# A stick-breaking loop whose triangle sums run over a rounded softplus and its rest

## The chip, the cores and the metric

One NeuronCore of a Trainium2 chip runs the whole program. The metric is device time in microseconds of one execution; the median of several runs counts. The engines have their own queues, each in order: TensorE (PE, with weight loads as PEld), VectorE (DVE), ScalarE (ACT), GpSimd (POOL), and SyncE (SP), which issues the DMAs. They meet by semaphores.

## What is computed

Two blocks of two layers each over 512 tokens and 1024 features: a state-space mixer, stick-breaking attention with its feed-forward layers, then a second block. The change touches the stick-breaking attention alone. Its core in the reference, for one block of queries:

```python
log_keep = jnp.where(visible, jax.nn.log_sigmoid(-logits), 0.0)
later = lax.cumsum(log_keep, axis=3, reverse=True) - log_keep
log_w = jnp.where(visible, jax.nn.log_sigmoid(logits) + later, -jnp.inf)
w = jnp.exp(log_w).astype(v.dtype)
outs.append(jnp.einsum('bhts,bshd->bthd', w, v[:, :t1]))
```

Since log_sigmoid(-z) is minus softplus(z), a weight is exp(z minus the sum of softplus over this key and all keys after it, up to the query). There are 16 heads of 64 features over 528 tokens (16 of them meta tokens).

## The kernel before

All heads are worked in pairs (e = 0, 1), eight pairs j, and each pair in three units u, u % 3 = 0, 1, 2: blocks of keys against their visible queries, laid side by side as 432, 416 and 512 columns on 128 partitions (keys on partitions). So there are 24 units (SBU), and a group of three is a pair of heads. Scores z lie in PSUM (PC, PS[0] or PS[1]: one bank for each unit of a group and head).

For a unit the engines do this, for both heads each:
- TensorE, `sb_scores`: z = kT q (L959) and a large negative number on hidden places through a bf16 matmul (L963).
- VectorE, `sb_softplus`: A = min(z, 17) from PSUM (L2130).
- ScalarE, `sb_softplus`: exp (L1525) and ln(1 + x) (L1529) in place in A.
- VectorE, `sb_keep`: SP = max(z, A), the softplus (L2135).
- GpSimd, `sb_later`: sums of SP over blocks of later keys into U, in units 0 and 1 of a group: additions and copies (L2480 to L2488).
- TensorE, `sb_sums`: adds to z in PSUM minus the sum within the block, as a triangle of minus ones times SP (L999), and minus the sums of the later blocks, as a matrix of minus ones times U (L1003 to L1009), all through `add` (L995), in f32; a matmul in f32 stands in the trace as two records.
- ScalarE, `sb_weights`: W = exp(z) (L1534).
- TensorE, `sb_outputs`: the output of the pair in PD (L1025). After the third unit ScalarE rounds the output (`sb_high`, L1538) and VectorE takes its rest (`sb_low`, L2140), for the projection `wo` that follows.

The order on each queue is written out. TensorE: scores 0 and 1, then for each u the sums of u, the scores of u + 2, the outputs of u - 1. Scores of u + 2 wait for the weights of u - 1, whose bank they take. ScalarE: softplus 0 and 1, then weights of u, softplus of u + 2. VectorE: minima of 0 and 1, keeps of 0 and 1, then for each u from 2 on the minima of u, the keeps of u, and after a group the rest of the pair before. GpSimd: for each pair the U sums of unit 0 and of unit 1; ahead of the loop it takes the rests of weights for `wo` (L2395).

A "rounded" operand (r32, fp32r in the trace) is f32 cut to fewer bits; a matmul of rounded operands stands in the trace as one record. Elsewhere in the kernel a product of two f32 matrices is made of three such matmuls (`three`, L705 to L707), over a rounded part and its rest.

Of the kernel before, what the change touches and what calls it, by code (L numbers as in the profile page):

```python
# [16 lines left out]
ALU = mybir.AluOpType  # L17
AX = mybir.AxisListType

P = 128  # L20
D = 1024
# [3 lines left out]
L = META + S  # L25
# [152 lines left out]
SBU = 3 * SBH // 2  # L178
SBW = 1360
# [45 lines left out]
def build(nc, x_in, stream, down, params_in, tables_in, out):  # L225
    ctx = ExitStack()
    with ctx:
# [16 lines left out]
        def sem(name):  # L244
            if name not in sems:
                sems[name] = ctx.enter_context(nc.semaphore(name))
            return sems[name]
# [4 lines left out]
        uT, uT_at = sb_at("uT", [P, KD, L])  # L252
# [7 lines left out]
        arena, arena_at = sb_at("arena", [P, ARENA])  # L260
# [6 lines left out]
        def prm(name, rows=P):  # L267
            at, n = PARAMS[name]
            return par[0:rows, at:at + n]
# [29 lines left out]
        def r32(ap, first=None):  # L299

            for at, cols, t in rounded[ap.tensor.name]:
                if at == first or first is None and at <= ap.offset < at + cols:
                    return bass.AP(tensor=t, offset=ap.offset - at if at else ap.offset,
                                   ap=((cols, P),) + tuple(ap.ap)[1:])

        def split(ap, first=None):

            return r32(ap, first).bitcast(F32)
# [35 lines left out]
        ident, ones = prm("ident"), prm("ones")  # L344
# [61 lines left out]
        def signal(eng, *what):  # L406

            eng.drain()  # L408
            for s in what:
                eng.sem_inc(s, 1)  # L410
# [62 lines left out]
        def decays(e):  # L473
# [3 lines left out]
        sbm = carve([("kT", 8, L), ("qT", 8, L), ("v", 5, D), ("W", 2, SBW), ("A", 2, SBW), ("SP", 2, SBW),  # L477
                     ("U", 2, 816)])

        def sb_zone(u):  # L480

            return [slice(0, 432), slice(432, 848), slice(848, 1360)][u % 3]
# [89 lines left out]
        def _(sp):  # L572
# [62 lines left out]
            for stage, n in STREAM:  # L635
                load_stage(stage, n, 1 if stage == "ssd" else 0)
                if stage in ("ev_z", "eout"):
                    for t in range(0, 1) if stage == "ev_z" else range(1, 4):
                        at = TABLES["decay"][0] + 2 * S * t
                        if t:  # L640
                            sp.wait_ge(sem("rt_x"), 3 * t)
                        else:
                            sp.wait_ge(h_upd, H_BASE["even"] + KD)
                        sp.dma_start(ev["decay"].rearrange("p a b -> p (a b)"), tables_in[:, at:at + 2 * S]
                                     ).then_inc(sem("decay_in"), 16)
                if stage == "od_vw":

                    sp.wait_ge(sem("pad2"), 1)
                    for which, (raw, moved) in enumerate((("kc", 1), ("vc", 1), ("ks", 0), ("kw", 0))):
                        sp.wait_ge(sem("odk_full"), 2 * which + 2)  # L650
                        for gg in range(NG):
                            src = odr[raw][DH * (gg % 2):DH * (gg % 2) + DH, gg // 2, :]
                            if moved:
                                dst = od["A2"][:, which, gg, :, :].rearrange("p j c -> p (j c)")
                                w = CB + 2
                                sp.dma_start(dst[0:DH, :], src).then_inc(sem("dup"), 16)
                                sp.dma_start(dst[DH:P, 0:15 * w], src[:, w:16 * w]).then_inc(sem("dup"), 16)
                                sp.dma_start(dst[DH:P, 15 * w:15 * w + CB], src[:, 1:1 + CB]).then_inc(sem("dup"), 16)
                            else:
                                dst = od["ksd" if raw == "ks" else "kwd"][:, gg, :]  # L660
                                sp.dma_start(dst[0:DH, :], src).then_inc(sem("dup"), 16)
                                sp.dma_start(dst[DH:P, :], src).then_inc(sem("dup"), 16)
                if stage == "od_z":
                    sp.wait_ge(sem("dup"), 16 * 10 * NG)
                    at, n = TABLES["cmp_bias"]
                    sp.dma_start(od["cmp_bias"].rearrange("p a b -> p (a b)"), tables_in[:, at:at + n]
                                 ).then_inc(sem("cmp_in"), 16)
            for k in range(0, KD, 2):
                sp.wait_ge(sem("out_full"), k + 2)
                sp.dma_start(out.rearrange("p (k l) -> p k l", k=KD)[:, k:k + 2, :], uv[:, k:k + 2, :]).then_inc(stored, 16)  # L670
# [5 lines left out]
        def _(pe):  # L676
# [267 lines left out]
                    last = nc.tensor.transpose(tile_of("vt", t)[0:n, k * P:(k + 1) * P], vT[:, k, at:at + n], ident)  # L944
                last.then_inc(ps_full, 1)
            project_units("sbq", 4, uT[:, :, SKIP:], uh[:, :, SKIP:])
            pe.wait_ge(sem("masks_full"), 1)
            pe.wait_ge(sem("qkv_full"), 3)
            neg_tri, neg_ones = prm("neg_tri"), prm("neg_ones")

# [41 lines left out]
            def sb_sums(u):  # L992

                def add(e, a, w, rhs):
                    return mm(sb_z(u, e)[:, a:a + rhs.shape[1]], w, rhs, start=False, stop=True, skip_group_check=True)  # L995

                for e in range(2):
                    pe.wait_ge(sem("sp_full2"), 2 * u + e + 1)
                    add(e, 0, neg_tri, sbm["SP"][:, e, sb_zone(u)])  # L999
                for e in range(2):  # L1000
                    if u % 3 == 0:
                        pe.wait_ge(sem("later"), 4 * (u // 3) + e + 1)
                        add(e, 400, neg_ones, sbm["SP"][:, e, 416:432])  # L1003
                        last = add(e, 128, neg_ones, sbm["U"][:, e, 0:144])
                    elif u % 3 == 1:
                        last = add(e, 128, neg_ones, sbm["U"][:, e, 144:416])
                    else:
                        pe.wait_ge(sem("later"), 4 * (u // 3) + e + 3)
                        last = add(e, 112, neg_ones, sbm["U"][:, e, 416:816])  # L1009
                    last.then_inc(sem("c_full"), 1)  # L1010
# [703 lines left out]
        def _(dve):  # L1714
# [401 lines left out]

            V.tensor_copy(ident_b[:, :], ident)
            V.tensor_copy(hidden_b[:, :], prm("hidden"))
            signal(dve, sem("masks_full"))
            inverse("sb", L)  # L2120
            scaled("sbv", 8, vT, L, done=sem("vT_full"), then=lambda j: gained_rest(2 + j // 2) if j % 2 else None)
            scaled("sbk", 8, sbm["kT"], L, done=sem("qkv_full"), then=lambda j: gained_rest(6 + j // 2) if j % 2 else None)
# [4 lines left out]
            def sb_softplus(u):  # L2127
                for e in range(2):
                    dve.wait_ge(sem("z_full"), 2 * u + e + 1)
                    V.tensor_scalar(sbm["A"][:, e, sb_zone(u)], sb_z(u, e), TOP, None, ALU.min).then_inc(sem("z_top"), 1)  # L2130

            def sb_keep(u):
                for e in range(2):
                    dve.wait_ge(sem("l_full"), 2 * u + e + 1)
                    V.tensor_tensor(sbm["SP"][:, e, sb_zone(u)], sb_z(u, e), sbm["A"][:, e, sb_zone(u)], ALU.max  # L2135
                                    ).then_inc(sem("sp_full2"), 1)

            def sb_low(j):
                dve.wait_ge(sem("oT_high"), j + 1)
                V.tensor_tensor(r32(ol[:, j, :], 0), sb_out(j), split(oh[:, j, :], 0), ALU.subtract  # L2140
                                ).then_inc(sem("oT_full"), 1)

            for u in range(2):
                sb_softplus(u)
            for u in range(2):
                sb_keep(u)
            for u in range(2, SBU):
                sb_softplus(u)
                sb_keep(u)
                if u % 3 == 2 and u >= 5:  # L2150
                    sb_low(u // 3 - 1)
            sb_low(SBH // 2 - 1)
            residual("wo", "ffn1", h1, uT, uh)
            ffn_dve(1)
# [144 lines left out]
                   then=lambda j: positions() if j == 4 else None)  # L2299
            V.memset(od["Vbd"][:, :, :], 0.0)  # L2300
            signal(dve, sem("vbd_zero"))
            dve.wait_ge(sem("cmp_in"), 16)

            def odd_x(n):

# [82 lines left out]
        def _(pool):  # L2388
# [84 lines left out]
            def sb_later(j, e, zone):  # L2473

                sp_, u_ = sbm["SP"][:, e, :], sbm["U"][:, e, :]
                pool.wait_ge(sem("sp_full2"), 6 * j + 2 * zone + e + 1)
                if zone == 0:
                    if j:
                        pool.wait_ge(sem("later"), 4 * j)
                    G.tensor_tensor(u_[:, 128:144], sp_[:, 400:416], sp_[:, 416:432], ALU.add)  # L2480
                    G.tensor_copy(u_[:, 0:128], sp_[:, 272:400])
                    G.tensor_copy(u_[:, 144:272], sp_[:, 0:128])
                    pool.drain()
                    G.tensor_tensor(u_[:, 272:416], sp_[:, 128:272], u_[:, 0:144], ALU.add).then_inc(sem("later"), 1)
                else:
                    G.tensor_copy(u_[:, 416:544], sp_[:, 432:560])
                    pool.wait_ge(sem("later"), 4 * j + e + 1)
                    G.tensor_tensor(u_[:, 544:816], sp_[:, 560:832], u_[:, 144:416], ALU.add).then_inc(sem("later"), 1)  # L2488

            for j in range(SBH // 2):  # L2490
                for zone in range(2):
                    for e in range(2):
                        sb_later(j, e, zone)
            rests("wo", "eout", skip=HS, units=HS)

            for n in range(len(MIX)):
# [181 lines left out]
```

## Time and profile before

| what | us |
|---|---|
| median of 3 runs (2367.15 to 2372.08) | 2370.17 |
| the profiled execution | 2371.59 |
| its span, first to last instruction | 2369.8 |
| TensorE matmul busy in it | 2244.4 (95%) |
| VectorE busy | 1242.4 (52%) |
| GpSimd busy | 987.7 (42%) |
| ScalarE busy | 920.8 (39%) |

The mean granted clock of TensorE is 0.977 of full speed. Busy shares are means over stages with different limits; what a change in one stage does is read from that stage. The chain of waits follows the work that ended last back in time; the timeline lists instructions in order, those of one line merged (x2 is two of them), with the idle time ahead of them and who ended it.

### The profile page before, as it was taken

The page shows a single profiled execution, that of the slowest core. Times are in us where ns is not written, and L with a number is a line of the kernel's source. Part 1 is how long each engine was busy: PE and PEld are TensorE (multiplying, and loading weights), DVE is VectorE, ACT ScalarE, POOL GpSimd, SP SyncE. Part 2 cuts the span into 40 slices and gives each one's busy share as a digit, 9 for nine tenths or more (in the row PEclk, how much of TensorE's full clock was granted, in tenths as well). Part 3 has the DMA queues.
Part 4 walks back from the last instruction along what each step waited for, and adds up shares of the span by engine and source line. Part 5 has one row for each costly group of instructions (what it writes and reads, how often), then busy time and mean ns, then how long its engine had stood idle before and what let it go on. Part 6 is the DMA issues. An engine that isn't in the chain of part 4 may idle for free.

```text
span 2369.8 us, 38520 instructions
## 1 busy us (share of the span) xinstructions
PE 2244.4 (95%) x15932; PEld 1958.7 (83%) x15932; DVE 1242.4 (52%) x1862; ACT 920.8 (39%) x1468; POOL 987.7 (42%) x908
## 2 busy tenths in 40 slices
PE   8999999889999999999998999999999899997997
PEld 7888888789999999975698989977785478885666
DVE  7676776878527634334378617732113551115663
ACT  4464645533223332346432313332223531225761
POOL 4444354445545530032244555544343243434751
PEclk9999999999999999999999999999999999998998
DMA  4211121122222232210022232222222022531100
GB/s 164 83 58 66 60 72 56 53 72 90 74 97 91 83 103 90 79 64 1 13 77 73 84 104 89 91 92 91 75 98 80 19 71 72 148 121 37 37 2 36
DMA packets 29372, 175.59 MB, mean 74 GB/s; under 512 B 3984, under 2 KB 4496, under 8 KB 12304
## 3 DMA queue, kind: packets, MB, share of 16 engines
q1 hardware_dynamic: 29200, 173.14, 21.0%
q8 instruction: 126, 2.06, 0.4%
q14 instruction: 46, 0.38, 0.1%
HBM read 166.71 MB, written 2.10 MB: 71 GB/s over the span
## 4 chain that ended last, share of the span: by engine, by line
PE 76%; DVE 13%; ACT 4%; DVEq 3%; issue 2%; POOL 1%; DMA 0%; SPq 0%; ACTq 0%; POOLq 0%
PE PS L705 19%; PE PS L706 19%; PE PS L707 19%; DVE arena L1865 3%; PE PS L995 2%; PE PC L1245 2%; PE PS L1225 1%; PE PD L1263 1%; DVE arena L2089 1%; DVEq L408 1%; PE PD L1025 1%; PE PD L705 1%; PE PD L706 1%; PE PD L707 1%; PE PC L995 1%
## 5 line engine op out<-in xcount | busy, mean ns | idle before, releaser
L707 PE MATMUL PS<-arena_r,ring_r 128*128 128x264 f32 (+2 forms) x3536 | 1083.9, 307 | 0.0
L2395 POOL TENSOR_TENSOR ring_r<-ring,arena_r 128x512 fp32r<-128x512 f32 (+1 forms) x456 | 597.8, 1342 | 854.6 <-ACT arena_r L1349 854.6
L707 PEld LDWEIGHTS PS<-arena_r,ring_r 128*128 128x128 f32 x3536 | 672.1, 190 | 30.7
L705 PE MATMUL PS<-arena_r,arena_r 128*128 128x264 f32 (+2 forms) x2160 | 654.9, 303 | 18.1 <-DVE arena_r L2056 5.2
L706 PE MATMUL PS<-arena_r,arena_r 128*128 128x264 f32 (+2 forms) x2160 | 648.6, 300 | 0.0
L705 PE MATMUL PS<-arena_r 128*128 128x264 f32 (+3 forms) x1568 | 494.4, 315 | 10.5 <-ACT arena L1504 3.7
L705 PEld LDWEIGHTS PS<-arena_r,arena_r 128*128 128x128 f32 x2160 | 410.9, 190 | 41.1 <-issue 14.6
L1349 ACT ACTIVATE arena_r<-ring 128x2048 fp32r<-128x2048 f32 (+1 forms) x146 | 262.3, 1796 | 458.2 <-PE PS L707 419.2
L706 PE MATMUL PS<-uT_r,arena_r 128*128 128x264 f32 (+2 forms) x1376 | 436.0, 317 | 0.0
L706 PEld LDWEIGHTS PS<-arena_r,arena_r 128*128 128x128 f32 x2160 | 411.3, 190 | 13.4 <-issue 0.7
L705 PEld LDWEIGHTS PS<-arena_r 128*128 128x128 f32 x1568 | 298.9, 191 | 33.1 <-ACT arena L1504 4.1
L706 PEld LDWEIGHTS PS<-uT_r,arena_r 128*128 128x128 f32 x1376 | 262.4, 191 | 17.4 <-issue 0.5
L2404 POOL TENSOR_TENSOR ring_r<-ring,arena_r 128x512 fp32r<-128x512 f32 x128 | 184.9, 1473 | 176.4 <-ACT arena_r L1349 175.6
L2023 DVE TENSOR_TENSOR hT<-hT,PS 128x512 f32<-128x512 f32 (+2 forms) x56 | 38.8, 693 | 239.7 <-PE PS L707 239.4
L2089 DVE SCALAR_TENSOR_TENSOR arena<-arena,par 128x528 f32<-128x528 f32 (+1 forms) x176 | 155.2, 882 | 13.1
L1771 DVE TENSOR_TENSOR arena<-PS,sd 128x512 f32<-128x512 f32 (+1 forms) x48 | 33.3, 695 | 238.5 <-PE PS L707 238.2
L1478 ACT ACTIVATE arena<-PS 128x528 f32<-128x528 f32 (+1 forms) x76 | 46.1, 606 | 257.0 <-PE PS L707 256.7
L2086 DVE TENSOR_SCALAR arena<-arena,par 128x528 f32<-128x528 f32 (+1 forms) x88 | 78.0, 887 | 69.5 <-ACTq L408 65.1
L2538 POOL TENSOR_SCALAR arena<-arena 128x128 f32<-128x128 f32 (+3 forms) x128 | 77.5, 621 | 81.3 <-DVE arena L2355 80.8
L707 PE MATMUL PD<-arena_r,ring_r 128*128 128x264 f32 x320 | 92.7, 290 | 0.0
L1684 ACT ACTIVATE arena<-arena 128x128 f32<-128x128 f32 (+3 forms) x128 | 71.1, 556 | 35.7 <-DVEq L408 31.3
L1865 DVE SCALAR_TENSOR_TENSOR arena<-arena,par 128x528 f32<-128x528 f32 x72 | 79.3, 1101 | 5.9 <-issue 0.5
(372 smaller groups left out, 3059.3 us busy)
## 6 DMA issues: line engine op xcount, KB each, us to landing
ring<-stream SPq DMA_DIRECT2D x130, 1024.0 KB, 4.8
ring<-down SPq DMA_DIRECT2D x32, 704.0 KB, 4.1
hT<-x_in SPq DMA_DIRECT2D x4, 528.0 KB, 7.2
arena<-tables SPq DMA_DIRECT2D x4, 512.0 KB, 4.0
arena<-arena SPq DMA_DIRECT2D x16, 128.0 KB, 2.4
out<-uT SPq DMA_DIRECT2D x4, 512.0 KB, 2.8
par<-params SPq DMA_DIRECT2D x1, 1634.5 KB, 13.8
arena<-arena SPq DMA_DIRECT2D x8, 136.0 KB, 3.1
```

The source lines that it names most:

```text
L705: mm(out_, r32(ah), r32(bh), start=start, stop=False)
L706: mm(out_, r32(ah), r32(b), start=False, stop=False)
L707: return mm(out_, r32(a), r32(bh), start=False, stop=stop)
L995: return mm(sb_z(u, e)[:, a:a + rhs.shape[1]], w, rhs, start=False, stop=True, skip_group_check=True)
L1349: A(r32(high_slot(h)[:, 0:width]), raw_slot(h)[:, 0:width], ACT.Copy).then_inc(sem("high_full"), 1)
L1684: A(x, x, ACT.Exp, bias=od["nm"][:, n % 4, i:i + 1], scale=-1.0, accum_out=od["rs"][:, n % 4, i:i + 1])
L1865: last = V.scalar_tensor_tensor(cv, raw[:, k:k + L], w(k), cv, ALU.mult, ALU.add)
L2086: V.tensor_scalar(out_, ffn[raw][:, 0:width], w(0), b, ALU.mult, ALU.add)
L2089: last = V.scalar_tensor_tensor(out_, ffn[raw][:, k:k + width], w(k), out_, ALU.mult, ALU.add)
L2395: last = G.tensor_tensor(r32(low[:, cut]), raw[:, cut], split(high[:, cut]), ALU.subtract)
L2404: last = G.tensor_tensor(r32(low[:, cut]), raw[:, cut], split(high[:, cut]), ALU.subtract)
L2538: last = G.tensor_scalar(x, x, od["rs"][:, n % 4, i:i + 1], od["gates"][:, 6 * t + 3 * e + 1 + b, a:a + 1], ALU.mult, ALU.mult)
```

## The change

The triangle's product with SP becomes two products of rounded operands. GpSimd rounds SP into sp_high (a product with two factors of one, `sb_rounded`), for all three units of a group, ahead of the U sums of that unit. VectorE takes the rest SP minus sp_high into sp_low (`sb_rest`): of unit 0 after the keeps of units 0 and 1, then at the start of each step u the rest of u - 1, ahead of the minima of u, and the last at the end. TensorE multiplies the rounded triangle with sp_high of both heads, then with sp_low of both, in place of one f32 product for each head. The triangle is copied once, by VectorE, into a rounded place (tri_r). The U sums stay as they are. Two semaphores fall away: masks_full, which TensorE awaited ahead of the loop, and cmp_in, whose transfer now counts on loaded_b.

```diff
--- before.py
+++ after.py
@@ -476,6 +476,11 @@
 
         sbm = carve([("kT", 8, L), ("qT", 8, L), ("v", 5, D), ("W", 2, SBW), ("A", 2, SBW), ("SP", 2, SBW),
                      ("U", 2, 816)])
+
+        SPL = sum(n * w for n, w in ((8, L), (8, L), (5, D), (2, 3 * SBW), (2, 816)))
+        sp_high = uT[:, :, :].rearrange("p k l -> p (k l)")[:, 0:2 * SBW].rearrange("p (e c) -> p e c", e=2)
+        sp_low = arena[:, SPL:SPL + 2 * SBW].rearrange("p (e c) -> p e c", e=2)
+        tri_r = arena[:, SPL + 2 * SBW:SPL + 2 * SBW + P]
 
         def sb_zone(u):
 
@@ -664,7 +669,7 @@
                     sp.wait_ge(sem("dup"), 16 * 10 * NG)
                     at, n = TABLES["cmp_bias"]
                     sp.dma_start(od["cmp_bias"].rearrange("p a b -> p (a b)"), tables_in[:, at:at + n]
-                                 ).then_inc(sem("cmp_in"), 16)
+                                 ).then_inc(sem("loaded_b"), 16)
             for k in range(0, KD, 2):
                 sp.wait_ge(sem("out_full"), k + 2)
                 sp.dma_start(out.rearrange("p (k l) -> p k l", k=KD)[:, k:k + 2, :], uv[:, k:k + 2, :]).then_inc(stored, 16)
@@ -944,7 +949,6 @@
                     last = nc.tensor.transpose(tile_of("vt", t)[0:n, k * P:(k + 1) * P], vT[:, k, at:at + n], ident)
                 last.then_inc(ps_full, 1)
             project_units("sbq", 4, uT[:, :, SKIP:], uh[:, :, SKIP:])
-            pe.wait_ge(sem("masks_full"), 1)
             pe.wait_ge(sem("qkv_full"), 3)
             neg_tri, neg_ones = prm("neg_tri"), prm("neg_ones")
 
@@ -995,8 +999,11 @@
                     return mm(sb_z(u, e)[:, a:a + rhs.shape[1]], w, rhs, start=False, stop=True, skip_group_check=True)
 
                 for e in range(2):
-                    pe.wait_ge(sem("sp_full2"), 2 * u + e + 1)
-                    add(e, 0, neg_tri, sbm["SP"][:, e, sb_zone(u)])
+                    pe.wait_ge(sem("sp_high"), 2 * u + e + 1)
+                    add(e, 0, r32(tri_r), r32(sp_high[:, e, sb_zone(u)]))
+                for e in range(2):
+                    pe.wait_ge(sem("sp_low"), 2 * u + e + 1)
+                    add(e, 0, r32(tri_r), r32(sp_low[:, e, sb_zone(u)]))
                 for e in range(2):
                     if u % 3 == 0:
                         pe.wait_ge(sem("later"), 4 * (u // 3) + e + 1)
@@ -2116,7 +2123,6 @@
 
             V.tensor_copy(ident_b[:, :], ident)
             V.tensor_copy(hidden_b[:, :], prm("hidden"))
-            signal(dve, sem("masks_full"))
             inverse("sb", L)
             scaled("sbv", 8, vT, L, done=sem("vT_full"), then=lambda j: gained_rest(2 + j // 2) if j % 2 else None)
             scaled("sbk", 8, sbm["kT"], L, done=sem("qkv_full"), then=lambda j: gained_rest(6 + j // 2) if j % 2 else None)
@@ -2135,6 +2141,14 @@
                     V.tensor_tensor(sbm["SP"][:, e, sb_zone(u)], sb_z(u, e), sbm["A"][:, e, sb_zone(u)], ALU.max
                                     ).then_inc(sem("sp_full2"), 1)
 
+            V.tensor_copy(r32(tri_r), prm("neg_tri"))
+
+            def sb_rest(u):
+                for e in range(2):
+                    dve.wait_ge(sem("sp_high"), 2 * u + e + 1)
+                    V.tensor_tensor(r32(sp_low[:, e, sb_zone(u)]), sbm["SP"][:, e, sb_zone(u)],
+                                    split(sp_high[:, e, sb_zone(u)]), ALU.subtract).then_inc(sem("sp_low"), 1)
+
             def sb_low(j):
                 dve.wait_ge(sem("oT_high"), j + 1)
                 V.tensor_tensor(r32(ol[:, j, :], 0), sb_out(j), split(oh[:, j, :], 0), ALU.subtract
@@ -2142,13 +2156,16 @@
 
             for u in range(2):
                 sb_softplus(u)
-            for u in range(2):
-                sb_keep(u)
+            sb_keep(0)
+            sb_keep(1)
+            sb_rest(0)
             for u in range(2, SBU):
+                sb_rest(u - 1)
                 sb_softplus(u)
                 sb_keep(u)
                 if u % 3 == 2 and u >= 5:
                     sb_low(u // 3 - 1)
+            sb_rest(SBU - 1)
             sb_low(SBH // 2 - 1)
             residual("wo", "ffn1", h1, uT, uh)
             ffn_dve(1)
@@ -2299,7 +2316,7 @@
                    then=lambda j: positions() if j == 4 else None)
             V.memset(od["Vbd"][:, :, :], 0.0)
             signal(dve, sem("vbd_zero"))
-            dve.wait_ge(sem("cmp_in"), 16)
+            dve.wait_ge(sem("loaded_b"), 32)
 
             def odd_x(n):
 
@@ -2487,10 +2504,19 @@
                     pool.wait_ge(sem("later"), 4 * j + e + 1)
                     G.tensor_tensor(u_[:, 544:816], sp_[:, 560:832], u_[:, 144:416], ALU.add).then_inc(sem("later"), 1)
 
+            def sb_rounded(u):
+
+                for e in range(2):
+                    pool.wait_ge(sem("sp_full2"), 2 * u + e + 1)
+                    G.tensor_scalar(r32(sp_high[:, e, sb_zone(u)]), sbm["SP"][:, e, sb_zone(u)], prm("ones")[:, 0:1],
+                                    prm("ones")[:, 0:1], ALU.mult, ALU.mult).then_inc(sem("sp_high"), 1)
+
             for j in range(SBH // 2):
                 for zone in range(2):
+                    sb_rounded(3 * j + zone)
                     for e in range(2):
                         sb_later(j, e, zone)
+                sb_rounded(3 * j + 2)
             rests("wo", "eout", skip=HS, units=HS)
 
             for n in range(len(MIX)):
```

## Rows read from the trace of the kernel before

**Rows 1.** Timeline (start, us; length; [idle before, releaser]): GpSimd and VectorE, loop's beginning
```profile
1034.18 4.96 POOL L2395 TENSOR_TENSOR ring_r<-ring,arena_r 128x512 fp32r<-128x512 f32 x4 [6.38 <-ACT arena_r L1349]
...
1039.08 0.24 POOL L2480 TENSOR_TENSOR arena<-arena 128x16 f32<-128x16 f32 x1
...
1041.21 0.49 POOL L2484 TENSOR_TENSOR arena<-arena 128x144 f32<-128x144 f32 x1
...
1034.59 1.12 DVE L2130 TENSOR_SCALAR arena<-PC 128x432 f32<-128x432 f32 x2 [1.71 <-PE PC L963]
...
1038.68 1.09 DVE L2135 TENSOR_TENSOR arena<-PS,arena 128x416 f32<-128x416 f32 x2 [0.65 <-ACT arena L1529]
...
1044.44 1.29 DVE L2130 TENSOR_SCALAR arena<-PS 128x512 f32<-128x512 f32 x2 [4.67 <-PE PS L963]
```

**Rows 2.** Timeline: VectorE's last minimum pair and TensorE's last output matmuls
```profile
1151.84 1.29 DVE L2130 TENSOR_SCALAR arena<-PS 128x512 f32<-128x512 f32 x2 [1.54 <-PE PS L963]
...
1160.63 1.87 PE L1025 MATMUL PD<-arena 128*64 128x400 f32 x12
```

**Rows 3.** By stage: us, then busy us (instructions) of five engines, clock, DMA
```profile
1060.00:1085.00 25.00, 25.00 (x142) 13.62 (x140) 12.66 (x22) 16.43 (x32) 6.13 (x20) 1.00 0.00 1
```

**Rows 4.** Chain of waits, one piece and its return a group later
```profile
1065.74 3.26 PE PS L995 x8
...
1081.11 3.26 PE PS L995 x8
```

**Rows 5.** Timeline of three units: VectorE's pairs, GpSimd's first operation
```profile
1074.98 1.29 DVE L2130 TENSOR_SCALAR arena<-PS 128x512 f32<-128x512 f32 x2 [1.54 <-PE PS L963]
...
1077.49 1.29 DVE L2135 TENSOR_TENSOR arena<-PS,arena 128x512 f32<-128x512 f32 x2 [1.22 <-ACT arena L1529]
...
1078.69 0.70 DVE L2140 TENSOR_TENSOR arena_r<-PD,arena_r 128x528 fp32r<-128x528 f32 x1
...
1079.96 1.12 DVE L2130 TENSOR_SCALAR arena<-PC 128x432 f32<-128x432 f32 x2 [0.57 <-PE PC L963]
...
1082.17 1.12 DVE L2135 TENSOR_TENSOR arena<-PC,arena 128x432 f32<-128x432 f32 x2 [1.08 <-ACT arena L1529]
...
1082.86 0.22 POOL L2480 TENSOR_TENSOR arena<-arena 128x16 f32<-128x16 f32 x1 [7.89 <-DVE arena L2135]
...
1085.58 1.09 DVE L2130 TENSOR_SCALAR arena<-PS 128x416 f32<-128x416 f32 x2 [2.29 <-PE PS L963]
...
1088.38 0.29 POOL L2486 COPY arena<-arena 128x128 f32<-128x128 f32 x1 [2.92 <-DVE arena L2135]
```

**Rows 6.** Timeline: rounded matmuls of 512 columns
```profile
1907.20 0.40 PE L705 MATMUL PS<-arena_r,arena_r 128*128 128x512 f32 x1
...
1907.43 0.39 PE L706 MATMUL PS<-arena_r,arena_r 128*128 128x512 f32 x1
```

**Rows 7.** Timeline: GpSimd's two-factor product, and VectorE's subtraction beside it
```profile
2194.14 1.52 POOL L2538 TENSOR_SCALAR arena<-arena 128x512 f32<-128x512 f32 x2 [1.81 <-DVE arena L2355]
...
2210.43 0.66 DVE L2378 TENSOR_TENSOR arena_r<-sq,arena_r 128x512 fp32r<-128x512 f32 x1
...
2210.61 1.44 POOL L2538 TENSOR_SCALAR arena<-arena 128x256 f32<-128x256 f32 x2 [0.53 <-DVE arena L2355]
...
2268.66 2.17 POOL L2538 TENSOR_SCALAR arena<-arena 128x256 f32<-128x256 f32 x4 [3.41 <-DVE arena L2355]
```

**Rows 8.** By line: duration ns min/median/max: VectorE's rounded subtraction
```profile
L2056 DVE TENSOR_TENSOR arena_r<-sq,arena_r x16: 694/702/709, 510.5 to 1258.2; 128x528 fp32r<-128x528 f32 x8, 128x514 fp32r<-128x514 f32 x8
...
L2100 DVE TENSOR_TENSOR arena_r<-arena,arena_r x44: 695/1623/1646, 508.2 to 1546.3; 128x528 fp32r<-128x528 f32 x22, 128x514 fp32r<-128x514 f32 x22
```

**Rows 9.** By stage: TensorE's granted clock (columns as Rows 3)
```profile
1036.00:1040.00 4.00, 1.72 (x4) 0.67 (x4) 3.13 (x6) 3.09 (x7) 3.85 (x7) 1.00 0.01 2
...
1044.00:1046.00 2.00, 2.00 (x7) 1.16 (x6) 1.29 (x2) 0.83 (x2) 0.00 (x0) 0.50 0.00 0
...
2180.00:2200.00 20.00, 15.35 (x167) 11.42 (x167) 12.01 (x37) 14.82 (x32) 13.48 (x20) 1.00 0.01 2
```

## The prediction

> **What bounds the kernel now.** I read the busy shares by stage first, to place the change, then the chain of waits inside the stage, then the timeline of single units, and last the prices of the operations that come in. The stick-breaking loop runs from 1034.6 us, where VectorE takes its first minimum [rows 1], to 1162.5 us, where the last output matmuls end (1160.63 + 1.87) [rows 2]: 128 of 2369.8 us. It holds 24 units, in groups of three (432, 416 and 512 columns for each of two heads). In the middle of it TensorE is busy 25.00 of 25.00 us at a granted clock of 1.00, VectorE 12.66, ScalarE 16.43, GpSimd 6.13 [rows 3]. The chain of waits in this stretch is TensorE alone; the same piece returns after one group, at 1065.74 and 1081.11: 15.37 us a group [rows 4]. The timeline shows the other engines waiting: ahead of its minimum VectorE sits idle for 0.57, 2.29 and 1.54 us in the three units, each time for TensorE's mask matmul (L963) [rows 5], in all 4.40 us of 15.37. So TensorE's sums are the bound, and every engine beside it has some slack.
>
> **What the change takes from TensorE.** The triangle's f32 matmul goes in two records; a unit of 512 columns with its 400-column U sum takes 3.26 us for eight records [rows 4], so 3.26 / (4 × 912) = 0.89 ns a column and record, 1.79 ns for an f32 matmul. A rounded pass of 512 columns starts 0.23 us after the one before it [rows 6], 0.45 ns a column; two products, high and rest, are 0.90. The group has 2 × 1360 triangle columns, so 2720 × 0.89 ns = 2.4 us less: 13.0 instead of 15.4. If TensorE stayed the bound this would be the whole story. The rest of the work is to see whether it does.
>
> **What it adds, and where that stands in VectorE's queue.** Each softplus is rounded by GpSimd (two a unit) and VectorE takes the rest of both. In VectorE's order the rest of unit u stands behind the keep of u and ahead of the minimum of u+1, and it waits for GpSimd. So a ring comes into being that isn't there now: minimum(u), exp, ln, keep(u), rounding(u), rest(u), minimum(u+1). Behind the waiting rest stand the minimum of the next unit, and behind that ScalarE's exp and ln of it. Two units no longer overlap on this ring, whatever TensorE does. Its length per unit:
> - From the minimum to GpSimd's first operation: 2.90 us for 432 columns (1079.96 to 1082.86) and 2.80 for 416 (1085.58 to 1088.38) [rows 5]. For 512 the keep starts 2.51 after the minimum; at 432 GpSimd started 0.69 after its keep, 0.09 more than half the pair's 1.12 plus the overlap; at 512 that is about 0.78: 3.29.
> - Rounding. The trace has no rounded product on GpSimd. The same two-factor product in f32 takes 1.52 us for two of 512 and 2.17 for four of 256 [rows 7]: 0.76 and 0.54 each, so 0.69 and 0.68 for 432 and 416 columns. Bounds: the plain copy, 0.29 for 128 columns [rows 5], with the same slope 0.49 to 0.56; and GpSimd's rounded subtraction, four of 512 in 4.96 us [rows 1], 1.24, by columns 1.0 to 1.24. I take the product, since it is the same operation. Two of them end at 4.28, 4.16 and 4.81.
> - The rests. VectorE's rounded subtraction from SBUF takes 0.702 us for 514 to 528 columns at the median [rows 8], which is what its keeps take for their columns, so a pair takes 1.12, 1.09 and 1.29 [rows 5]. But the same form at L2100, in a stage where GpSimd is at work, has a median of 1.62 us [rows 8]. And where VectorE's subtraction (2210.43 for 0.66) ran into GpSimd's product, two products of 256 took 1.44 instead of half of 2.17, 1.09 [rows 7]: 0.35 us late, about what was left of the subtraction. A keep, which reads PSUM and one SBUF operand, was not slowed beside GpSimd's subtractions at 1038.68 [rows 1]. So I let a rest and a GpSimd operation exclude each other. The second rounding follows the first at once, so the first rest, which has its input by then, stands still until both are over, and one short GpSimd operation (0.22 or 0.29 [rows 5]) slips in between the rests in the first two units.
> - Sums: 4.28 + 1.12 + 0.22 = 5.62; 4.16 + 1.09 + 0.25 = 5.50; 4.81 + 1.29 = 6.10 (the subtraction of L2140, which ended 4.41 after its minimum [rows 5], is hidden under the roundings). Less 0.08 each for the overlap of neighbours: 16.95 us a group.
>
> The Trainium skill, page "SBUF — State Buffer", section "SBUF: two separate sides", says it as a rule: VectorE and GpSimd share a port pair, an instruction holds it to its end, and a VectorE operation with two SBUF inputs blocks against a GpSimd operation that reads SBUF. It speaks against putting the rest beside the rounding; by this rule the time is that of the forecast, without it that of the first rival. The trace agrees in the 0.35 us above.
>
> **The sum.** From the minimum of unit 2 (1044.44 [rows 1]) to that of unit 23 (1151.84 [rows 2]) are seven groups: 7 × 16.95 = 118.65 against 107.40 now: +11.2. *Head:* GpSimd is busy with weight rests until 1039.1 [rows 1], the first keeps are long done, and the roundings of unit 0 go ahead of the U sums there: 1039.08 + 1.38 = 1040.46; the U work that now ends at 1041.70 takes 2.62 and lets two rests in (1.1): 1044.2; then unit 1's roundings to 1045.5 and rests to 1046.9, which the minimum of unit 2 waits for: +2.5 (without exclusion +1.0). *Tail:* now 10.66 us from the last minimum to the end of the last outputs [rows 2]. Then: rests end 6.10, low product and U sums (0.2 + 1.33) 7.65, outputs 22 and 23 (1.87, the second held by ScalarE's weights) about 9.6: −1.0. In all +12.7 us. TensorE's own 2.4 us a group buys nothing any more, as it waits on the ring; nor do the weights: ScalarE does them after ln, at some 2.7 to 4 us of the ring, where it is idle.
>
> *At nothing:* the wait for the masks falls away (long satisfied), the bias load's semaphore is another for the same transfer, and the copy of the triangle lies in VectorE's idle 1.71 us ahead of its first minimum [rows 1]; should it slip, it costs its few tenths once. sp_high lies in uT and sp_low in the arena, both unused in this loop.
>
> The profiled execution took 2371.59 us for a span of 2369.8; the median of the three runs is 2370.17, 1.4 below. So 2371.6 + 12.7 = 2384.3 for such an execution, and 2383 for the median. The bound for same is 0.2%, 4.7 us, about what a measurement of this kernel can tell from no change.
>
> **The rivals.**
> 1. *No exclusion; the rests run beside the second rounding.* Then a unit takes 2.90 + 1.38 + 0.09 + 0.60 − 0.08 = 4.89; 4.75; and 5.63 (here L2140 is in the way): 15.27, as good as 15.37 now: 7 × −0.10, +1.0, −1.1: −0.8, 2369.4. Should the rounding also cost only as much as the copy (0.49), it is 14.5 a group: −6.1 + 0.6 − 1.1 = −6.6: 2363.6, faster. This mechanism decides from the point where the ring is shorter than 15.37. For it: GpSimd and VectorE have separate queues, and the shortest of L2100, 0.70 [rows 8], shows that not each one is held. Against it: the median of that line, and the 0.35. Chance 0.27, a third of it faster.
> 2. *TensorE stays the bound*, because the ring is not closed as I read it: 7 × −2.4 and about −1 for the ends: 2352. It needs units that overlap on VectorE, against the order of its queue. Chance 0.05, faster.
> 3. *The rounding costs GpSimd what its rounded subtraction costs.* Ring 6.36 + 6.2 + 7.06 = 19.6: 7 × 4.2 + 4 − 1 = +32: 2402. For it: only rounded outputs of that price stand in the trace. Against it: the price there is that of two inputs. Chance 0.06.
> 4. *TensorE's clock falls*, since it now idles some 4 us of 17. In the head TensorE was busy for 1.72 of the 4 us from 1036, and from 1044 to 1046 it was granted 0.50 [rows 9], the lower level of 1.2 GHz. At that level all through, a group takes about 26 us: +76, 2446. Against it: at 2180 to 2200 TensorE was busy 15.35 of 20, 77% as here, at 1.00 [rows 9]; and the ring doesn't pass through TensorE, which has 2 to 4 us to spare on it. Chance 0.07.
>
> **How the numbers follow.** The forecast (exclusion, product's price) has 0.55: 2383, from 2374 (the rounding at the copy's price: 15.75 a group, 2.7 + 2 − 1) to 2392 (a GpSimd operation slipped in ahead of each rest, 24 × 0.25, and a head at half clock, +2 to 3). Range 8 in 10: the forecast and the whole first rival, 0.82: 2363 to 2392; rivals 2, 3 and 4 are left out. Faster: 0.09 + 0.05 = 0.14. Same: the other two thirds of rival 1, 0.18. Slower: 0.55 + 0.06 + 0.07 = 0.68.
>
> **What would show it.** In the profile after: four triangle records a unit on TensorE, as many as now, that take half the time; TensorE busy about 13 of 17 us in the middle of the loop; VectorE's minimum no longer waiting for L963 but standing right behind the rest, and the rest waiting for GpSimd; minimum to minimum 5.5, 5.4 and 6.0 us; the second rounding with no pause behind the first, and rests and GpSimd operations that don't overlap. A minimum that still waits for TensorE would make the forecast wrong, and so would a rounding of 1.2 or 0.5 us.

## The result: slower by 0.4%

| | median us | runs | ratio to before (95% interval) |
|---|---|---|---|
| before | 2370.11 | 6 | |
| after | 2379.38 | 6 | 1.0040 (1.0023 to 1.0058) |
| after, a second time | 2378.51 | 12 | 1.0051 (1.0033 to 1.0068), before 2370.45 in 23 runs |

The kernel became 8 to 9 us slower by the medians (9 to 12 by the ratios), where +12.7 was forecast. Here and below medians and ratios go by the fast runs alone (two slow ones, 3082.58 us in e4 and 5183.77 us in e7, are left out), and a ratio is taken over all of these runs, so it is not the quotient of the two medians. The profiled execution of after took 2374.16 us, span 2372.4, only 2.6 us above that of before, but its loop is 11.8 us longer: it runs from VectorE's first minimum at 1026.72 to the end of the last outputs at 1166.42, 139.7 us, against 127.9 [rows 1, 2]. In that execution the loop simply began 7.9 us earlier. The code ahead of it differs only by the copy of the triangle and the two semaphores, and the lead is won far ahead of the change: VectorE's instruction at 446.33 us of before stands at 439.26 in after, 7.07 us earlier; from 260 to 280 us TensorE's granted clock was 0.83 in before and 1.00 in after. Over the twelve profiles of this case the first minimum moves between 1025.2 and 1034.6 us. So below, kernels are compared by their medians, and in the traces by the loop alone.

The profile after, by stage, where before had 25.00, 12.66, 16.43 and 6.13 us of TensorE, VectorE, ScalarE and GpSimd in 25 [rows 3]:

```profile
1060.00:1085.00 25.00, 22.02 (x135) 12.87 (x136) 17.83 (x30) 13.56 (x28) 14.57 (x29) 1.00 0.00 1
1085.00:1110.00 25.00, 23.42 (x131) 13.56 (x130) 16.88 (x28) 15.21 (x31) 15.60 (x28) 0.86 0.00 1
```

TensorE now has pauses, and in the second stretch its granted clock is 0.86. The chain of waits of after, where before showed nothing but TensorE in this loop [rows 4]:

```profile
1055.43 0.65 DVE arena_r L2149
1056.08 0.61 DVE arena L2136
1056.71 1.23 ACT arena L1532 x2
1058.49 1.29 DVE arena L2141 x2
1059.78 0.61 DVE arena_r L2154
1060.40 1.55 DVE arena_r L2149 x2
...
1071.77 0.65 DVE arena_r L2149
1072.42 0.61 DVE arena L2136
```

TensorE is gone from it here. (It comes back at 1085.91 us for some 9 us, where the clock dips, and in the tail.) Rest (L2149), minimum (L2136), exp (L1532), keep (L2141), rest: the ring of the forecast; the group returns after 16.34 us (1055.43 to 1071.77). The same stretch on VectorE, start and length, and in brackets the idle time ahead and who ended it:

```profile
1072.34 1.27 DVE L2136 TENSOR_SCALAR arena<-PS 128x512 f32<-128x512 f32 x2
1074.83 1.29 DVE L2141 TENSOR_TENSOR arena<-PS,arena 128x512 f32<-128x512 f32 x2 [1.21 <-ACT arena L1536]
...
1076.65 1.63 DVE L2149 TENSOR_TENSOR arena_r<-arena,uT_r 128x512 fp32r<-128x512 f32 x2
1078.20 1.11 DVE L2136 TENSOR_SCALAR arena<-PC 128x432 f32<-128x432 f32 x2
1080.39 1.12 DVE L2141 TENSOR_TENSOR arena<-PC,arena 128x432 f32<-128x432 f32 x2 [1.08 <-ACT arena L1536]
1081.84 0.66 DVE L2149 TENSOR_TENSOR arena_r<-arena,uT_r 128x432 fp32r<-128x432 f32 x1 [0.32 <-POOL uT_r L2511]
1082.94 0.61 DVE L2149 TENSOR_TENSOR arena_r<-arena,uT_r 128x432 fp32r<-128x432 f32 x1 [0.44 <-POOL uT_r L2511]
1083.48 1.07 DVE L2136 TENSOR_SCALAR arena<-PS 128x416 f32<-128x416 f32 x2
```

No minimum waits for TensorE in this stretch (0.57, 2.29 and 1.54 us before, [rows 5]); each stands right behind a rest, and the rests wait for GpSimd. From unit 3 on a single minimum of the loop still waits for TensorE, 0.51 us at 1089.26, during the dip of the clock. The units take 5.86 us (512) and 5.28 (432), and 5.19 (416) in the groups without a dip. GpSimd in the same stretch:

```profile
1075.62 1.51 POOL L2511 TENSOR_SCALAR uT_r<-arena,par 128x512 fp32r<-128x512 f32 x2 [1.62 <-DVE arena L2141]
1081.10 1.81 POOL L2511 TENSOR_SCALAR uT_r<-arena,par 128x432 fp32r<-128x432 f32 x2 [3.96 <-DVE arena L2141]
1082.88 0.21 POOL L2497 TENSOR_TENSOR arena<-arena 128x16 f32<-128x16 f32 x1
```

Two roundings of 512 take 1.51 us, as forecast from the f32 product [rows 7]. Two of 432 take 1.81, more than two of 512, since the first rest (1081.84) runs in the middle of them. Each for itself:

```profile
1081.10 0.70 POOL L2511 TENSOR_SCALAR uT_r<-arena,par 128x432 fp32r<-128x432 f32 x1 [3.96 <-DVE arena L2141]
...
1081.78 1.12 POOL L2511 TENSOR_SCALAR uT_r<-arena,par 128x432 fp32r<-128x432 f32 x1
```

### The profile page after: what moved, and what is told of

The parts are those of the page before. It is cut to its first block, busy times and chain, and to the rows that moved or that the text cites. A ratio compares the mean times of both kernels' runs of the same rounds, so it can differ in the third digit from the quotient of the medians.

```text
span 2372.4 us, 38615 instructions
## 1 busy us (share of the span) xinstructions
PE 2234.9 (94%) x15932; PEld 1954.3 (82%) x15932; DVE 1272.5 (54%) x1911; ACT 918.9 (39%) x1468; POOL 1033.4 (44%) x956
## 4 chain that ended last, share of the span: by engine, by line
PE 68%; DVE 15%; ACT 5%; POOL 4%; issue 4%; DVEq 3%; POOLq 1%; SPq 0%; DMA 0%; ACTq 0%
PE PS L710 18%; PE PS L711 18%; PE PS L712 18%; DVE arena L1872 3%; POOL ring_r L2412 2%; PE PC L1252 2%; PE PS L1232 1%; PE PD L1270 1%; DVE arena L2096 1%; DVEq L408 1%; ACT arena L1532 1%; PE PD L710 1%; PE PD L711 1%; PE PD L712 1%; PE PS L1094 1%
```

## The experiments

The loop of each kernel, from the traces: first minimum, end of the last outputs, their difference, and the time of a group where no clock dip lies in it. Medians are of the runs, with the ratio to before and its interval.

| kernel | first, end | loop us | group us | median us | ratio |
|---|---|---|---|---|---|
| before | 1034.59, 1162.50 | 127.9 | 15.37 | 2370.1 to 2370.7 | |
| after | 1026.72, 1166.42 | 139.7 | 16.33 | 2379.38 | 1.0040 (1.0023 to 1.0058) |
| e11 after again | 1026.76, 1164.56 | 137.8 | 16.33 | 2378.51 | 1.0051 (1.0033 to 1.0068) |
| e2 f32 sums back | 1032.43, 1170.98 | 138.6 | 16.35 | 2379.30 | 1.0047 (1.0028 to 1.0065) |
| e9 scores first | 1033.85, 1173.64 | 139.8 | 16.34 | 2378.15 | 1.0036 (1.0022 to 1.0051) |
| e1 minimum first | 1032.83, 1167.62 | 134.8 | 15.77 | 2372.45 | 1.0022 (1.0005 to 1.0039) |
| e7 both orders | 1027.12, 1138.92 | 111.8 | 12.91 | 2350.17 | 0.9925 (0.9904 to 0.9945) |
| e8 both orders, copy | 1027.21, 1138.81 | 111.6 | 12.91 | 2342.88 | 0.9902 (0.9880 to 0.9923) |
| e10 before, scores first | 1028.89, 1154.77 | 125.9 | 15.00 | 2367.21 | 0.9989 (0.9975 to 1.0004) |
| e4 copy | 1033.87, 1163.49 | 129.6 | 15.15 | 2370.44 | 1.0007 (0.9989 to 1.0025) |
| e5 ScalarE rounds | 1025.22, 1155.06 | 129.8 | 15.06 | 2365.43 | 0.9989 (0.9975 to 1.0004) |
| e6 ScalarE rounds, minimum first | 1025.50, 1154.78 | 129.3 | 15.42 | 2368.64 | 1.0007 (0.9991 to 1.0022) |

**Does TensorE count at all? (e2)** TensorE takes the f32 product of the softplus again and waits for neither rounding nor rest; GpSimd and VectorE do their new work as in the changed kernel.

```diff
-                    pe.wait_ge(sem("sp_high"), 2 * u + e + 1)
-                    add(e, 0, r32(tri_r), r32(sp_high[:, e, sb_zone(u)]))
-                for e in range(2):
-                    pe.wait_ge(sem("sp_low"), 2 * u + e + 1)
-                    add(e, 0, r32(tri_r), r32(sp_low[:, e, sb_zone(u)]))
+                    pe.wait_ge(sem("sp_full2"), 2 * u + e + 1)
+                    add(e, 0, neg_tri, sbm["SP"][:, e, sb_zone(u)])
```

> TensorE takes the triangle's f32 product with the softplus again, as before the change, and waits for the keeps alone; GpSimd's rounding and VectorE's rests are done as in the changed kernel, and read by nobody. Theory A (the ring on VectorE sets the time): nothing is lost with TensorE's saving; groups stay at 16.3 us, 2375 to 2381, the head and the tail perhaps 2 us shorter since the sums don't wait for the rests. Theory B (TensorE and its waits set the time): with its waits for roundings and rests gone the loop is back at 15.4 us a group, 2368 to 2372; if its work alone counted, 8 x 2.4 us more than the changed kernel, 2398.

2379.3 us, groups of 16.35: nothing lost with the whole saving on TensorE taken away, and nothing won with its waits gone. Theory B falls. VectorE's timeline of this kernel shows the ring as in after (5.28 us from minimum to minimum):

```profile
1067.61 1.11 DVE L2133 TENSOR_SCALAR arena<-PC 128x432 f32<-128x432 f32 x2
...
1072.35 0.61 DVE L2146 TENSOR_TENSOR arena_r<-arena,uT_r 128x432 fp32r<-128x432 f32 x1 [0.45 <-POOL uT_r L2508]
1072.89 1.08 DVE L2133 TENSOR_SCALAR arena<-PS 128x416 f32<-128x416 f32 x2
```

**Opening the ring on VectorE (e1).**

```diff
-                sb_rest(u - 1)
                 sb_softplus(u)
+                sb_rest(u - 1)
                 sb_keep(u)
```

> VectorE takes the minimum of unit u+1 ahead of the rest of unit u; everything else is the changed kernel. Theory A (the ring minimum, exp, ln, keep, rounding, rest, next minimum, closed by the order of VectorE's queue, sets the time): the ring opens, groups fall from 16.34 us to 13.0 (TensorE bound) to 14.2 (two units of latency, about 9.4 us), 7 x 2.1 to 3.3 less than the changed kernel: 2356 to 2366. Theory B (the order is innocent: TensorE's new waits for two roundings and two rests in each unit, and its clock that falls while it idles, set the time): within 4 us of the changed kernel, 2375 to 2384.

2372.45 us and groups of 15.77: 7 us less than the changed kernel, so the order matters, but outside both ranges (Theory A's 2356 to 2366 is missed by 6), and not below before. The chain of waits of this kernel names what I had left out:

```profile
1084.08 1.12 DVE arena L2136 x2
1085.20 1.21 DVE arena_r L2149 x2
...
1086.46 1.84 PE PS L999 x5
1088.30 1.00 PE PS L963 x8
1089.30 0.19 PE PS L967 x2
...
1089.51 1.09 DVE arena L2136 x2
```

Minima of one unit, rests of the unit before, low products and U sums of that unit on TensorE, scores of a later unit (L963, L967), its minima: 1.12 + 1.21 + 1.84 + 1.00 + 0.19 and some gaps, 5.43 us for one unit. It is a second ring, closed by TensorE's queue, in which the scores stand behind the sums; 5.43 + 5.17 + 5.17 = 15.77 us a group. The theory was changed to two rings (A2), and tested by the order of TensorE, with VectorE's and alone.

```diff
-                sb_sums(u)
                 if u + 2 < SBU:
                     sb_scores(u + 2)
+                sb_sums(u)
```

> Only TensorE's order: scores of unit u+2 ahead of the sums of unit u; VectorE's queue as in the changed kernel. Theory A2: the first ring (minimum to rest to next minimum) doesn't pass through TensorE and stays: 16.3 us a group, 2375 to 2381. Theory D (the scores come too late, so that TensorE's order alone is at fault): groups fall below 15.4, at or under 2370.

> VectorE takes the minimum of unit u+1 ahead of the rest of unit u, and TensorE takes the scores of unit u+2 ahead of the sums of unit u. With the first alone a group took 15.77 us, and its chain went minimum, rest, low products and U sums, scores, minimum: a second ring through TensorE's queue. Theory A2 (two rings, each closed by the order of one queue): with both orders changed TensorE's work bounds the loop, 13.0 to 13.6 us a group, loop 114 to 118 us, 2354 to 2361. Theory C (what is left of the loss is the exclusion between VectorE and GpSimd and the latency of rounding and rest, not an order): 15.2 to 15.8 a group, 2368 to 2373.

TensorE's order alone (e9) gives 2378.15 us and groups of 16.34: nothing, as the first ring is still closed. Both orders together (e7) give 2350.17, 20 us below before, a little under the expected range; the loop takes 111.8 us. In its chain of waits the same piece returns after 12.91 us, and TensorE is busy through the whole stretch:

```profile
1058.54 2.37 PE PS L999 x8
...
1071.45 2.37 PE PS L999 x8
```

```profile
1065.00:1085.00 20.00, 20.00 (x146) 13.02 (x142) 18.08 (x31) 15.09 (x31) 14.45 (x25) 1.00 0.01 2
```

The piece with the 512 columns takes 2.37 us where it took 3.26 [rows 4], 0.89 less; 15.37 less the 2.4 of the forecast is 12.97. So the change's saving appears once nothing else holds the loop; how much of it is the rounded products' own, the next run tells.

**Is that gain the order's own? (e10)** The kernel before with TensorE's order alone.

> The kernel before the change with TensorE's order alone: scores of unit u+2 ahead of the sums of unit u, f32 sums as they were. If the gain of the run with both orders is the two rounded products' (2.4 us a group), TensorE, busy without a pause before, stays the bound at 15.4 us a group: 2366 to 2372. If it is the order's own, groups fall to 13.2 here too: 2350 to 2356.

2367.21 us, groups of 15.00, TensorE busy throughout (20.00 of 20.00 us):

```profile
1075.00:1095.00 20.00, 20.00 (x118) 10.98 (x116) 9.44 (x17) 11.73 (x25) 6.59 (x20) 1.00 0.00 1
```

The order brings 0.37 us a group by itself, and the interval of its ratio reaches past 1. The rest of e7's 2.46 a group, 15.00 to 12.91, is the rounded products': 2.09, where the forecast had 2.4.

**What the rounding costs (e4, e8).** GpSimd's plain copy into the rounded place, in the changed kernel and in the one with both orders.

```diff
-                    G.tensor_scalar(r32(sp_high[:, e, sb_zone(u)]), sbm["SP"][:, e, sb_zone(u)], prm("ones")[:, 0:1],
-                                    prm("ones")[:, 0:1], ALU.mult, ALU.mult).then_inc(sem("sp_high"), 1)
+                    G.tensor_copy(r32(sp_high[:, e, sb_zone(u)]), sbm["SP"][:, e, sb_zone(u)]
+                                  ).then_inc(sem("sp_high"), 1)
```

> GpSimd rounds by its plain copy in place of the product with two factors of one. The price of a rounding copy is in no trace: the f32 copy took 0.29 us for 128 columns. Theory A: two roundings of a unit stand in the ring, the second one stretched by a rest; at the copy's price (0.2 us less each) a group takes about 1.0 to 1.2 us less, 2370 to 2373; at the price of a two-input operation (1.1 us) 2.5 more, 2397. Theory B: within 4 us of the changed kernel whatever the copy costs, since GpSimd has time to spare.

> Both orders as in the run with the two, and GpSimd rounds by its copy (0.55 us in place of 0.70 to 0.77). Theory A2: with the rings open the price of the rounding lies beside TensorE's work: within 3 us of the run with both orders and the product, 2353 to 2361. Theory C: 1.2 us a group less than it.

The copy (CAST in the trace; duration in ns as min/median/max) took:

```profile
L2511 POOL CAST uT_r<-arena x48: 531/549/617, 1038.4 to 1157.5; 128x432 fp32r<-128x432 f32 x16, 128x416 fp32r<-128x416 f32 x16, 128x512 fp32r<-128x512 f32 x16
```

The product in the kernel after, for comparison, 687/767/1271. In the closed ring this brings 1.18 us a group, as Theory A had it, and 2370.44 us, level with before; Theory B, to which it was all the same, falls again. In the open kernel it changes the loop by 0.2 us (111.8 to 111.6), as A2 said. Both medians lie under what I expected, and they differ by some 7 us, but this can't be put down to the copy: the two profiled executions took 2343.46 and 2343.42 us, and the runs of either kernel lie in two groups some 7 us apart (e7 2343.46, then 2349.66 to 2352.11; e8 2341.90 to 2343.42, then 2348.82 and 2351.22). What parts the groups no run here tests; between the profiles of before and after a shift of this size came about ahead of the loop.

**Rounding on another engine (e5, e6).** ScalarE rounds, in its queue behind exp and ln of the same unit, once with the orders of the changed kernel, once with the minimum first.

```diff
+            def sb_rounded(u):
+                for e in range(2):
+                    act.wait_ge(sem("sp_full2"), 2 * u + e + 1)
+                    A(r32(sp_high[:, e, sb_zone(u)]), sbm["SP"][:, e, sb_zone(u)], ACT.Copy).then_inc(sem("sp_high"), 1)
...
                 if u + 2 < SBU:
                     sb_softplus(u + 2)
                 if u >= 3 and u % 3 == 0:
                     sb_high(u // 3 - 1)
+                if u + 2 < SBU:
+                    sb_rounded(u + 2)
```

> ScalarE rounds in place of GpSimd; VectorE's and TensorE's orders as in the changed kernel. The first ring stays closed, but its roundings (0.53 us each for 432 columns) and rests need not exclude each other. Theory A2: by the rows of the run with ScalarE's rounding 4.5 + 4.4 + 5.6 = 14.5 us a group, 7 x 1.8 less than the changed kernel and some 3 us less at the ends: 2362 to 2368. If rounding and rest cost by their durations alone, whoever does them, 16.3 less 6 x 0.16 = 15.4 a group: 2370 to 2373.

> ScalarE rounds the softplus in place of GpSimd (0.53 us each for 432 columns, by its output copies), behind the softplus of the same unit, and VectorE takes the next minimum ahead of the rest. Theory A: ring open and shorter, no exclusion between VectorE and GpSimd in the rounding, TensorE bound: 13.0 to 13.6 us a group, 2351 to 2360, at or below the kernel with the order alone. Theory B: within 4 us of the changed kernel, or slower as ScalarE gets 3.3 us a group more to do.

e5 came to 2365.43, inside the range, with a group of 15.06 where 14.5 was worked out and 15.4 for the other reading; it decides between them only half. Its rests on VectorE show why:

```profile
1080.64 1.50 DVE L2158 TENSOR_TENSOR arena_r<-arena,uT_r 128x416 fp32r<-128x416 f32 x2
...
1086.38 1.28 DVE L2158 TENSOR_TENSOR arena_r<-arena,uT_r 128x512 fp32r<-128x512 f32 x2
```

The pair of 416 columns takes 1.50 us, longer than the pair of 512 with 1.28. In the first case GpSimd's U sums run beside it; in the third unit of a group there are none. So the exclusion did not go with the rounding, it was handed to the U sums. e6 was expected at 2351 to 2360 and came to 2368.64: the same second ring as in e1 (15.42 a group), which the expectation, written ahead of e1's trace, didn't know.

**The changed kernel again (e11).**

> The changed kernel once more, for a second profile of the same program. What belongs to the loop comes back: 16.3 us a group but for groups in which TensorE's clock falls, a loop of 137 to 140 us, 2374 to 2384. What lies ahead of the loop, which began 7.9 us earlier in the first profile after than in the one before, need not: 1027 to 1035 us.

2378.51 us, the loop 137.8 us, the first minimum at 1026.76.

## Why the prediction was right

Right were the sign, the cause and the size within its range (2363 to 2392; 2383 forecast, 2379.4 measured). Step by step:

- *TensorE's saving, 2.4 us a group, worth nothing:* shown by e2 (take it away, and nothing is lost) and by e7 with e10 (open the rings, and it comes, at 2.09).
- *The ring:* shown by its place in the chain of waits, and by e1, e4 and e5, each of which shortens one of its links or opens it. Its links up to GpSimd's start were as forecast: 2.90 us from the minimum of 432 columns (1078.20 to 1081.10), 2.90 forecast, and 3.28 from that of 512 (1072.34 to 1075.62), 3.29 forecast.
- *The price of the rounding:* taken from the f32 product, 0.76 for 512; two took 1.51. The bound from the rounded subtraction (rival 3) is out. The bound from the copy is close to what the copy costs, 0.53 to 0.62 against 0.49 to 0.56.
- *The exclusion:* right that there is one; its size is the term that was mis-sized. The forecast laid both roundings, both rests and, in the first two units, a short GpSimd operation end to end: 5.54, 5.42 and 6.02. (That makes 16.98; the 16.95 of the sum is a slip of 0.03.) Measured are 5.28, 5.19 and 5.86, 16.33 a group. I let the first rest stand still until both roundings were over. With 512 columns it does; with 432 and 416 it starts 0.04 us after the end of the first rounding (1081.10 + 0.70, to 1081.84), and the second rounding is the one that is late: 1.12 us instead of 0.70, 1.81 for the pair. The same pair took 1.39 in e1, where no rest stands beside it:

```profile
1087.02 1.39 POOL L2511 TENSOR_SCALAR uT_r<-arena,par 128x432 fp32r<-128x432 f32 x2 [3.28 <-DVE arena L2141]
```

The order alone would not shorten a sum. Two other things did. The short GpSimd operation (0.22 and 0.25 in the sum) cost next to nothing: at 1082.88 it runs beside the second rest, which takes 0.61, 0.60 without it in e1. And who waits is late by less than the other's whole length: the second rounding by 0.42 for a rest of 0.66, and the first rest of 512 columns (below) ends at 1077.68, 0.55 after the two roundings (1075.62 + 1.51), where the second rest takes 0.68.

```profile
1076.65 1.03 DVE L2149 TENSOR_TENSOR arena_r<-arena,uT_r 128x512 fp32r<-128x512 f32 x1
```

Seven groups of 16.33 are 114.3 us, 6.9 longer than before; measured, from the minimum of unit 2 to that of unit 23, they are 115.4 us (1039.56 to 1154.94) against 107.4, +8.0, since some hold a dip of the clock. Forecast: +11.2. Rival 1, with no exclusion, would have been 15.27. Its point for itself, that the shortest operation of L2100 [rows 8] was not held, does not stand: in the trace of before nine of the 44 took about 0.70, none of them with a GpSimd operation beside it; the other 35 had one, and took 1.28 to 1.65.
- *Head:* 12.84 us from the first minimum to that of unit 2, against 9.85: +3.0, forecast +2.5. The path there is not quite the forecast's. The rests of unit 1, which the minimum was to wait for, end at 1038.45, 11.7 us after the first minimum, +1.9. For another 1.12 us the minimum waits for TensorE, whose clock is halved from 1036 to 1040 and whose scores stand behind the sums; in e9, with the scores first, the same stretch takes 11.68 us.

```profile
1039.56 1.29 DVE L2136 TENSOR_SCALAR arena<-PS 128x512 f32<-128x512 f32 x2 [1.12 <-PE PS L967]
```

```profile
1036.00:1040.00 4.00, 4.00 (x13) 2.17 (x13) 1.69 (x3) 1.06 (x2) 4.00 (x6) 0.50 0.01 2
```

- *Tail:* 11.48 us from the last minimum, against 10.66: +0.8, forecast −1.0. Here rival 4 was at work on a small scale. TensorE had stood idle for 2.34 us; some 2 us later its clock was halved, and the four records of the last U sums took 2.87 us, where four like them took 1.51 in e11. The timeline and the stage:

```profile
1159.38 1.14 PE L1032 MATMUL PD<-arena 128*64 128x272 f32 x12 [2.34 <-DVE arena_r L2154]
...
1161.70 2.87 PE L999 MATMUL PS<-arena,par 128*128 128x400 f32 x4
```

```profile
1162.00:1164.00 2.00, 2.00 (x4) 0.71 (x3) 0.00 (x0) 0.60 (x1) 0.00 (x0) 0.50 0.00 0
```

In e11, e1, e4 and e6, where no such dip fell in it, the tail is 9.86 to 9.87 us: −0.8, near the forecast. In e11 TensorE had stood idle for the same 2.34 us, and its clock stayed at 1.00. Inside the loop such dips occur too, in both profiles of the changed kernel; there the ring doesn't pass through TensorE, and a dip costs 0.1 to 0.8 us. One of them, in the profile after (the minimum that followed came 5.78 and 6.10 us later in place of 5.19 and 5.87):

```profile
1085.00:1087.00 2.00, 1.46 (x9) 0.97 (x8) 1.09 (x2) 1.43 (x4) 1.40 (x4) 0.78 0.00 0
1087.00:1089.00 2.00, 2.00 (x6) 0.50 (x6) 1.29 (x2) 0.53 (x1) 2.00 (x3) 0.50 0.00 0
```

Sum of the loop in the two profiles: +11.8 and +9.9 us, forecast +12.7; of the medians, +9.3 and +8.1. Of the +11.8 some 2.5 us are dips of the clock (0.9 in the groups, 1.6 in the tail) and 1.1 the wait in the head, none of which stands in the forecast's sum. That the first profile comes so near 12.7 is partly luck: the ring was forecast too long, and TensorE's clock was left out of the sum.

What the forecast did not see is that VectorE's queue was only the first of two rings. Had the change been made with the minimum ahead of the rest, I would have forecast TensorE's bound, 13 us a group, and been wrong by the 2.8 us a group that the scores behind the sums cost.

By the rule of the Trainium skill that the prediction weighed (page "SBUF — State Buffer", section "SBUF: two separate sides") a VectorE operation with two SBUF inputs and a GpSimd operation that reads SBUF exclude each other. The trace agrees: 1.81 us for a pair of roundings with a rest in between, 1.39 without. By the record the delay is 0.42 us, less than the rest's 0.66.

## What to carry to other kernels

Where work is added between two engines, write down each queue's order and look for a closed walk: here the helper's result was awaited ahead of the next unit's first step, and that turned a loop with 4.4 us of slack a group into one that is 1.0 us too long, whatever the saving on the busiest engine. Moving the waiting instruction one place back, on both queues that closed a ring, made the same change worth 20 us (0.9925 of before) in place of a loss of 9. And after one ring is opened, read the chain of waits again before expecting the engine's floor: the next ring was 0.6 us a group shorter, not gone.

## What the runs showed of the hardware that I had not expected

- GpSimd's plain copy rounds f32 in 0.55 us (median for 416 to 512 columns), its product with two factors of one in 0.70 (median in e7): the copy is the cheaper rounding by a fifth.
- Where a rounding and the rest behind it stood ready together, who was held depended on the operation. After a product the rest started 0.04 us behind it and the second product was late (0.70, then 1.12). After a copy, in e4, the rest started as close behind, the second copy was on time (1.06 for the pair), and the rests took 1.48 for their pair, where those of after took 0.66 and 0.61:

```profile
1085.05 1.06 POOL L2511 CAST uT_r<-arena 128x432 fp32r<-128x432 f32 x2 [3.93 <-DVE arena L2141]
...
1085.64 1.48 DVE L2149 TENSOR_TENSOR arena_r<-arena,uT_r 128x432 fp32r<-128x432 f32 x2
```

- TensorE's clock fell to 0.50 (1.2 GHz) for some microseconds in loops in which it was busy for 22 to 23 of 25 us, not only after the long pause at the head. In the loop of the changed kernel this cost 0.1 to 0.8 us a dip, in that of e9 1.1 (6.26 us from minimum to minimum in place of 5.19); in the tail, where everything waits for TensorE, 1.6 us (11.48 against 9.86).
